# Memory value projection and one key unit in a three-product split, conv steps dealt out anew

## The edit

Units 7 to 15 go to the split form. ScalarE casts the tokens and each unit's weights to fp32r highs, VectorE subtracts to get the lows (those of the weights overwrite the ring slot), and TensorE waits for the low of a unit and takes three products for each plane. A value unit now holds half of the 1024 rows for 256 columns, so that two units fill one bank and ScalarE takes values out in pairs. The 64 conv steps that were left at this point are dealt out in other portions between the subtractions. Units 12 to 15 become split units in the same places, and the waits that counted 16 taken units count 12.

```diff
+        mem_hi = at("mem_hi", [P, KC, N_MEM], h_end, F32R)
+        mem_lo = at("mem_lo", [P, KC, N_MEM], h_end + 8192, F32R)
+        memw_hi = [at("memw_hi%d" % n, [P, 1024], off, F32R) for n, off in enumerate((PA, MIDDLE, MIDDLE + 4096))]
+        memw_lo = [at("memw_lo%d" % n, [P, 1024], raw_off + 4096 * n if n < 3 else f_g_off + 4096 * (n - 3), F32R) for n in range(5)]
...
-                name, first = [x for x in (("w_mk", R_MK), ("w_mv", R_MV)) if x[1] <= n][-1]
-                return by_planes, planes_of(a[name][0], (n - first) * P)
+                if n < R_MV:
+                    return by_planes, planes_of(a["w_mk"][0], (n - R_MK) * P)
+                j, half = divmod(n - R_MV, 2)
+                return (lambda slot: slot[:, :].rearrange("p (k f) -> p k f", k=KH)), \
+                    a["w_mv"][0].rearrange("(k p) f -> p k f", p=P)[:, KH * half:KH * (half + 1), 256 * j:256 * (j + 1)]
...
-        MEM_BANK = [2] + [7] * 4 + [3, 7] * 2 + [3, 2] * 3 + [3]
+        MEM_BANK = [2] + [7] * 4 + [3, 7, 3]
+        MEMV_BANK, MEMV_FREE = (7, 3, 2, 3), (KC - 1, KC, 0, KC + 2)
+        SPLIT_FROM = KC - 1
+        MEM_TAKEN = KC + 4
...
             def mem_product(n, planes):
                 slot = ring1.slot(R_MK + n)
-                if n < KC:
-                    for k in planes:
-                        mm = pe.matmul(ps[:, MEM_BANK[n], 0:N_MEM], slot[:, k * P:(k + 1) * P], mem_t[:, k, :], start=(k == 0), stop=(k == KC - 1))
-                else:
-                    for t in range(2):
-                        for k in planes:
-                            mm = pe.matmul(ps[:, MEM_BANK[n], t * P:(t + 1) * P], mem_t[:, k, t * P:(t + 1) * P], slot[:, k * P:(k + 1) * P],
-                                           start=(k == 0), stop=(k == KC - 1))
+                for k in planes:
+                    mm = pe.matmul(ps[:, MEM_BANK[n], 0:N_MEM], slot[:, k * P:(k + 1) * P], mem_t[:, k, :], start=(k == 0), stop=(k == KC - 1))
                 return mm
 
             def mem_known(n):
@@ -1770,6 +1775,29 @@
             def mem_unit(n):
                 mem_known(n)
                 mem_product(n, range(KC)).then_inc(ring1.used, 1)
+
+            def mem_split_unit(n):
+                pe.wait_ge(memw_low, n - SPLIT_FROM + 3)
+                whi, wlo = memw_hi[(n - SPLIT_FROM) % 3], memw_lo[(R_MK + n) % len(ring_a)]
+                if n < KC:
+                    pe.wait_ge(mk_taken, n - (MEM_BANK[n] != MEM_BANK[n - 1]))
+                    for k in range(KC):
+                        out, w = ps[:, MEM_BANK[n], 0:N_MEM], slice(k * P, (k + 1) * P)
+                        pe.matmul(out, whi[:, w], mem_hi[:, k, :], start=(k == 0), stop=False)
+                        pe.matmul(out, whi[:, w], mem_lo[:, k, :], start=False, stop=False)
+                        mm = pe.matmul(out, wlo[:, w], mem_hi[:, k, :], start=False, stop=(k == KC - 1))
+                else:
+                    j, half = divmod(n - KC, 2)
+                    if half == 0 and MEMV_FREE[j]:
+                        pe.wait_ge(mk_taken, MEMV_FREE[j])
+                    for t in range(2):
+                        for i in range(KH):
+                            k = KH * half + i
+                            out, w, tok = ps[:, MEMV_BANK[j], t * 256:(t + 1) * 256], slice(i * 256, (i + 1) * 256), slice(t * P, (t + 1) * P)
+                            pe.matmul(out, mem_hi[:, k, tok], whi[:, w], start=(k == 0 and t == 0), stop=False, skip_group_check=True)
+                            pe.matmul(out, mem_lo[:, k, tok], whi[:, w], start=False, stop=False, skip_group_check=True)
+                            mm = pe.matmul(out, mem_hi[:, k, tok], wlo[:, w], start=False, stop=(k == KC - 1), skip_group_check=True)
+                mm.then_inc(ring1.used, 1)
...
                     if i in (2, 5):
-                        mem_unit(5 + 2 * d + (i - 2) // 3)
+                        (mem_unit if d == 0 else mem_split_unit)(5 + 2 * d + (i - 2) // 3)
                 d_scores(d)
-            mem_unit(9)
+            mem_split_unit(9)
...
             pe.transpose(ps[0:72, 6, 0:P], mx_pad[:, 0:72], ident).then_inc(d_pe, 1)
-            mem_unit(10)
+            mem_split_unit(10)
             pe.wait_ge(d_dve, 4)
             pe.matmul(ps[:, 6, P:P + 1], nm_row[:, :, :].rearrange("p j q -> p (j q)"), ones[:, 0:1], start=True, stop=True).then_inc(d_pe, 1)
-            mem_unit(11)
+            mem_split_unit(11)
...
-                    m = n - KC
-                    act.activation(mv_n[:, :, m * P:(m + 1) * P], ps[:, MEM_BANK[n], 0:2 * P].rearrange("p (t n) -> p t n", t=2), ACT.Copy).then_inc(mk_taken, 1)
+                    j = (n - KC) // 2
+                    act.activation(mv_n[:, :, j * 256:(j + 1) * 256], ps[:, MEMV_BANK[j], :].rearrange("p (t n) -> p t n", t=2),
+                                   ACT.Copy).then_inc(mk_taken, 1)
+
+            def memw_cast(n):
+                ring1.known(act, R_MK + n)
+                if n == SPLIT_FROM:
+                    act.wait_ge(heads_done, 1)
+                elif n < SPLIT_FROM + 3:
+                    act.wait_ge(ring1.used, R_MK + SPLIT_FROM)
+                    act.wait_ge(memw_low, 2)
+                else:
+                    act.wait_ge(ring1.used, R_MK + n - 2)
+                act.activation(memw_hi[(n - SPLIT_FROM) % 3][:, :], ring1.slot(R_MK + n)[:, :], ACT.Copy).then_inc(memw_high, 1)
...
+                    if d == 0 and i == 2:
+                        act.wait_ge(pv_mm, 4)
+                        for half in range(2):
+                            act.activation(mem_hi[:, KH * half:KH * (half + 1), :], mem_t[:, KH * half:KH * (half + 1), :], ACT.Copy).then_inc(memw_high, 1)
+                        memw_cast(7)
+                    if (d, i) in ((0, 2), (0, 5), (1, 2)):
                         mem_taken(5 + 2 * d + (i - 2) // 3)
+                    for n, at_turn in ((8, (0, 8)), (9, (1, 1)), (10, (1, 5)), (11, (1, 7))):
+                        if (d, i) == at_turn:
+                            memw_cast(n)
             mem_taken(9)
-            mem_taken(10)
+            memw_cast(12)
...
+            memw_cast(13)
             mem_taken(11)
             act.wait_ge(d_pe, 5)
             act.activation(p_tr[:, 0, :], ps[:, 0, :], ACT.Copy).then_inc(dpt_act, 1)
-            mem_taken(12)
+            memw_cast(14)
+            memw_cast(15)
...
+            def mem_lows():
+                for half in range(2):
+                    planes = slice(KH * half, KH * (half + 1))
+                    dve.wait_ge(memw_high, half + 1)
+                    dve.tensor_tensor(mem_lo[:, planes, :], mem_t[:, planes, :], mem_hi[:, planes, :].bitcast(F32), ALU.subtract).then_inc(memw_low, 1)
...
+            def memw_subtract(n):
+                dve.wait_ge(memw_high, n - SPLIT_FROM + 3)
+                dve.tensor_tensor(memw_lo[(R_MK + n) % len(ring_a)][:, :], ring1.slot(R_MK + n)[:, :],
+                                  memw_hi[(n - SPLIT_FROM) % 3][:, :].bitcast(F32), ALU.subtract).then_inc(memw_low, 1)
...
-                        conv_steps(12 if (d, i) in ((0, 1), (0, 5), (1, 2), (1, 4)) else 0)
+                        if (d, i) == (0, 5):
+                            mem_lows()
+                        for n, at_turn in ((7, (0, 7)), (8, (1, 2)), (9, (1, 4))):
+                            if (d, i) == at_turn:
+                                memw_subtract(n)
+                        conv_steps({(0, 1): 12, (0, 5): 4, (0, 7): 3, (1, 2): 6, (1, 4): 6, (1, 8): 6}.get((d, i), 0))
...
-            conv_steps(4 * CONV_WIDTH)
+            memw_subtract(10)
+            conv_steps(5)
...
+            memw_subtract(11)
             dve.wait_ge(d_pe, 2)
             dve.tensor_copy(stat[:, 36:37], ps[:, 6, P:P + 1]).then_inc(d_dve, 1)
+            memw_subtract(12)
+            conv_steps(3)
             dve.wait_ge(dexp_done, 3)
             dve.tensor_reduce(stat[:, 40:41], stat[:, 32:35], AX_X, ALU.add).then_inc(d_dve, 1)
             dve.wait_ge(d_pe, 4)
@@ -2631,9 +2700,13 @@
             dve.reciprocal(stat[:, 41:42], ps[:, 6, 192:193]).then_inc(d_dve, 1)
             dve.wait_ge(d_pe, 6)
             dve.tensor_copy(p_tr[:, 1, :], ps[:, 1, :]).then_inc(d_dve, 1)
+            memw_subtract(13)
+            conv_steps(4 * CONV_WIDTH)
             dve.wait_ge(d_pe, 7)
             dve.wait_ge(d_dve, 8)
             dve.tensor_scalar(o_b[:, :], ps[:, 7, 0:KV_LORA], stat[:, 41:42], None, ALU.mult).then_inc(d_dve, 1)
+            memw_subtract(14)
+            memw_subtract(15)
```

More of the change, by code:

```diff
@@ L1329, in hybrid_layer @@
              "maxima", "exps", "probs_turned", "probs_act", "probs_dve", "values", "sums_known", "sums_spread", "sums_taken", "heads_done"))
+        memw_high, memw_low = sem("memw_high"), sem("memw_low")
         (turned_pe, turned_act, turned_dve, sc_mm, mx_done, d_pe, d_dve, dexp_done, dpt_act, mk_taken, mko_pe, mko_act, mkv_stored, cvs) = (sem(n) for n in (
@@ L1490, in _ @@
```

(25 more changed lines are left out.)

## The computation

```python
def memory_kv(mem, mem_norm, w_mk, w_mv):          # mem (1, 256, 1024), w_mk and w_mv (1024, 1024)
    mn = rmsnorm(mem, mem_norm)
    mk = (mn @ w_mk).reshape(B, N_MEM, MEM_HEADS, MEM_HEAD_DIM)
    mv = (mn @ w_mv).reshape(B, N_MEM, MEM_HEADS, MEM_HEAD_DIM)
    return mk, mv
```

## Where the time went without the edit

| | |
|---|---|
| three runs | 1111.54, 1128.98, 1150.59 us (median 1128.98) |
| profiled execution | 1109.56 us, span 1107.8 us |
| spans of the 8 cores | 1103.3 to 1107.8 us, mean granted TensorE clock 0.993 to 0.998 |
| busy share of the span | TensorE 98%, VectorE 53%, ScalarE 37%, GpSimd 47% |
| shares of the chain that ended last | TensorE 89%, VectorE 6%, DMA 3%, ScalarE 1% |
| lines of the changed products in that chain | L1757 (key units) 3%, L1761 (value units) 3% |

### Its profile

One profiled execution on the slowest core, in us unless ns is written; L12 is line 12 of the kernel. 1 busy time (PEld: TensorE's weight loads), 2 busy tenths in 40 slices (PEclk: granted clock), 3 DMA queues, 4 the chain that ended last, 5 costly groups with the idle time before them and its releaser, 6 DMA issues.

```text
span 1107.8 us, 21466 instructions; the slowest of 8 cores (1103.3 to 1107.8 us)
## 1 busy us (share of the span) xinstructions
PE 1081.4 (98%) x8847; PEld 1047.1 (95%) x8847; DVE 591.2 (53%) x1328; ACT 406.0 (37%) x853; POOL 525.6 (47%) x386
## 2 busy tenths in 40 slices
PE   5999999999999999999999999999999999999997
PEld 5999999999999999998999999998878899899997
DVE  4686454444535536439788788971578712222202
ACT  5763333333333333334344334733543142220001
POOL 1166686776776877769789978620010000000000
PEclk9999999999999999999999999999999999999999
DMA  7111133143143243355754450348075357979960
GB/s 208 49 50 47 58 118 113 58 126 105 58 144 87 71 131 87 93 176 180 226 172 134 134 165 28 97 118 227 1 244 168 91 166 223 298 223 284 301 245 20
DMA packets 134867, 152.99 MB, mean 138 GB/s; under 512 B 4488, under 2 KB 113613, under 8 KB 133234
## 3 DMA queue, kind: packets, MB, share of 16 engines
q1 hardware_dynamic: 134177, 146.82, 43.6%
q0 software_dynamic: 448, 4.72, 1.3%
q10 hardware_dynamic: 146, 0.09, 0.0%
HBM read 131.12 MB, written 19.57 MB: 136 GB/s over the span
## 4 chain that ended last, share of the span: by engine, by line
PE 89%; DVE 6%; DMA 3%; ACT 1%; POOL 1%; issue 1%; SPq 0%; DVEq 0%; POOLq 0%; ACTq 0%
PE ps L865 12%; PE ps L860 12%; PE ps L864 11%; PE ps L2117 7%; PE ps L939 5%; PE ps L943 5%; PE ps L942 5%; PE ps L2133 4%; PE ps L1994 3%; PE ps L1761 3%; PE ps L1757 3%; PE ps L1667 2%; PE ps L820 1%; PE ps L823 1%; PE ps L824 1%; PE ps L1817 1%
## 5 line engine op out<-in xcount | busy, mean ns | idle before, releaser
L860 PE MATMUL ps<-op_hi_S,home_hi 128*128 128x258 f32 x640 | 180.7, 282 | 1.2 <-ACT st_copy L1035 1.2
L865 PE MATMUL ps<-op_hi_S,home_lo 128*128 128x258 f32 x640 | 181.1, 283 | 0.0
L864 PE MATMUL ps<-op_lo_S,home_hi 128*128 128x258 f32 x640 | 180.1, 281 | 0.0
L939 PE MATMUL ps<-g_hi,home_hi 128*128 128x258 f32 x560 | 159.0, 284 | 2.5 <-issue 2.3
L942 PE MATMUL ps<-g_lo,home_hi 128*128 128x258 f32 x560 | 158.7, 283 | 0.0
L943 PE MATMUL ps<-g_hi,home_lo 128*128 128x258 f32 x560 | 158.4, 283 | 0.0
L1142 DVE TENSOR_TENSOR ps<-st_copy,ps 128x258 f32<-128x258 f32 x120 | 50.6, 429 | 186.6 <-PE ps L865 176.2
L865 PE MATMUL ps<-op_hi_A,home_lo 128*128 128x258 f32 x480 | 135.7, 283 | 0.0
L860 PE MATMUL ps<-op_hi_A,home_hi 128*128 128x258 f32 x480 | 135.5, 282 | 0.0
L864 PE MATMUL ps<-op_lo_A,home_hi 128*128 128x258 f32 x480 | 135.4, 282 | 0.0
L1212 POOL TENSOR_TENSOR home_lo<-home_v,home_hi 128x512 fp32r<-128x512 f32 x80 | 106.3, 1338 | 35.3 <-ACT home_hi L950 35.3
(11 more groups left out here) (404 smaller groups left out, 2377.3 us busy)
## 6 DMA issues: line engine op xcount, KB each, us to landing
g_v<-g_keep SPq DMA_DIRECT2D x35, 516.0 KB, 4.3
g_keep<-st SPq DMA_DIRECT2D x10, 1290.0 KB, 6.9
f_raw<-in_ffn_w_gate SPq DMA_DIRECT2D x22, 512.0 KB, 4.8
f_raw<-in_ffn_w_up SPq DMA_DIRECT2D x22, 512.0 KB, 5.1
ring_b<-in_ffn_w_gate SPq DMA_DIRECT2D x11, 1024.0 KB, 6.9
ring_b<-in_ffn_w_up SPq DMA_DIRECT2D x11, 1024.0 KB, 8.2
ring_b<-in_ffn_w_down SPq DMA_DIRECT2D x11, 1024.0 KB, 6.7
f_raw<-in_ffn_w_down SPq DMA_DIRECT2D x12, 512.0 KB, 5.1
```

The source lines that it names most:

```text
L860: mm = pe.matmul(out, w, xhi[:, k, q], start=self.STARTS[unit] and k == 0, stop=False, skip_group_check=True)
L864: pe.matmul(out, w, xlo[:, k, q], start=False, stop=False, skip_group_check=True)
L865: mm = pe.matmul(out, lo, xhi[:, k, q], start=False, stop=self.STOPS[unit] and k == KH - 1, skip_group_check=True)
L939: mm = pe.matmul(out, whi, xhi, start=(p in self.SPAN_STARTS and i == 0), stop=False, skip_group_check=True)
```

## On the chip

Faster: a run takes 0.6% less time than it did.

Over ten runs of each, the kernel with the change takes 0.994 of the time of the one before, with a 95% interval of 0.9925 to 0.9954: about 6.7 of 1110 us (5.1 to 8.3). The medians of all runs are 1113.07 us (1102.85 to 1247.21) against 1120.26 us (1110.16 to 1257.13). They are spread so widely because in part of the executions of every kernel, and in nearly all on the chip of the experiments, some cores were granted a lower TensorE clock (in the traces of the experiments 0.81 from about 960 us on), and the ratio leaves these executions out. The profiled execution took 1103.78 us.

What follows compares the result with a forecast made beforehand. TensorE was taken to bound the kernel around the change, so savings on its nine changed units come off the end: 1109.6 us less 6.8 us saved plus 1 us of small waits, about 1104 us, range 1098 to 1125.

Steps and rivals of the forecast that it cites:

- what the saving was subtracted from: Whole kernel: the forecast sum started from 1109.6 us, took off 6.8 us and added 1 us, giving about 1104 us.
- The wide upper end: Whole kernel: 1125 us, top of the predicted range, said to leave room also for the spread of the runs before.
- The size of the saving: Nine changed units on TensorE: key unit saves 0.6 us, eight value units 0.78 us each, 6.8 us together.
- Small waits of perhaps 1 us: After the change: most of the saving stays, perhaps 1 us lost to small waits; the stage behind is TensorE-bound.
- VectorE hides the lows only because conv steps are pushed behind them: VectorE, 851 to 895 us: busy 28.8 of 44 us, so 13.4 us of subtractions fit only with conv steps pushed back.
- The way to the other side: Nine units: each waits for its 1.2 us cast and 1.2 us subtraction, 22 us added, 6.8 saved, about 1125 us.
- The price of a pass: Changed units on TensorE: 0.12 us per split product, from the first stage's 258-column ones; 24 take 2.87 us.

## Review

### Why the prediction missed although the stage did what it said

The main cause of the outcome: TensorE bounds the stretch from the turned keys to the output projection, and the nine changed units (key unit 7, value units 8 to 15) take 26.1 us on it in place of 32.6 us. These 6.5 us come off the stretch on every core (64.6 to 58.1 us), and the kernel's ratio of 0.994 is 6.7 us.

- **The step that failed: what the saving was subtracted from.** The prediction wrote 1109.6 - 6.8 + 1, about 1104 us. 1109.6 us was the profiled execution; the median of the three runs of before was 1128.98 us, and against it 1104 us reads as 2.2% faster, although the chances put 0.89 on a change within 2%. The measured change is 0.6%. The sum supported 5.8 us, 0.5%, and no more; a time named from one execution was set beside a median that others had pulled up by 19 us. The wide upper end covered that spread; the likeliest time did not.
- **The size of the saving.** A unit of 24 split products was put at 2.87 us; the nine took 2.80 to 3.05 us, mean 2.90, since the first pass behind another step takes up to 0.32 us where the others take 0.12. That makes 6.5 us, not 6.8.
- **Small waits of perhaps 1 us.** This term had no row behind it, and no loss shows: what lies behind the stretch took 190.7 to 192.5 us on the eight cores before and 190.7 to 192.4 us after, in the mean 191.2 us both times. In each kernel three cores wait there for weights of the output projections, 0.5 to 1.5 us, and not the same three. In the profiled execution of the changed kernel the slowest core was the one that waited 1.3 us; that its 1103.78 us lies so close to 1104 is in part luck.
- **VectorE hides the lows only because conv steps are pushed behind them.** This held, and more sharply than it was put. It made the eleven lows in 13.2 us and was busy for 39.1 of the 44 us before 895 us; TensorE waited for none. With the conv steps put back where they were and all else as changed, the stretch took 62.7 us: 4.6 of the 6.5 us were gone. TensorE waited 2.8 us for copies of turned keys, which queued behind lows and conv steps, and 0.7 us for a low. Dealing the steps out anew is therefore not a side matter: without it over two thirds of the gain are lost.
- **The way to the other side, casts and lows in the open at 22 us**, did not come: each low is done, at the latest, while the unit before it is multiplied.
- **The price of a pass.** The prediction carried the pace of the first feed-forward's split passes over to the new units, and it fitted: 0.12 us there, 0.117 us here. What the width does to this price was not in it. A split pass costs nearly the same at 128 columns (0.111 us) and at 256 (0.117 us), but a plain one costs by its columns: 0.112 us at 128 (3.57 us for 32), 0.216 us at 256 (3.46 us for 16). So the new cut of the weights alone, in plain float32, makes half as many passes of nearly twice the length, and the stretch took 63.6 us, 1.0 us less than before. With the split but the old cut into 128 columns, a unit took 5.31 us, against 3.57 us for the plain form and 2.80 us for the whole change, and the stretch took 80.7 us or more. The cut alone gives 1.0 us, the split alone costs time, and together, with the conv steps dealt anew, they give 6.5 us.

The Trainium skill, page "TensorE: Matmul & The Clock Gate", section "LDWEIGHTS (loading the stationary operand)", puts a weight load at its columns divided by 1.2 in nanoseconds, which is 107 ns for 128 columns. Every pass here, plain or split, loads a stationary operand of 128 columns, and the split passes follow one another at 111 ns (128 moving columns) and 117 ns (256), close above that figure; that the load is what bounds them was not tried. The Trainium skill, page "FP8 and Floating Point Precision", section "TensorE Precision Notes", counts four passes for a full float32 product. The trace has two records for one, and two such records of 256 columns took 0.43 us (3.46 us for eight products) against 0.35 us for three split passes.

With one of the three products left out, 72 passes fewer, the stretch fell by 5.7 us instead of the 8.5 that they cost, and VectorE was busy for 24.6 of 26 us while TensorE waited for its lows. So the changed kernel is bound by TensorE, and VectorE is the next bound, which keeps a saving on TensorE of this size from coming off whole.

### What to carry to other kernels

Before a float32 product is split in three, price its passes at the width they will have, in both forms: here three split passes of 256 columns cost less than the plain product (0.35 us against 0.43), and three of 128 columns half as much again (0.33 us against 0.22), so the cut of the operand decides. Work that an engine must do just in time for another goes ahead of work that only has to be finished by the end of the stage. A saving of some microseconds is forecast as a difference or a ratio, and laid on the same statistic that the result will be compared with.

### What the runs showed of the hardware beyond that

In the run with the split and the old cut, the granted clock fell inside the stretch while TensorE had been busy without a gap: on one core 1.00 until 925 us and 0.51 in the mean from there to 935 us, on the other seven 0.50 to 0.59 in the same ten microseconds. 0.50 is 1.2 GHz of 2.4. The changed kernel, with the same split in wide passes, kept 1.00 through the whole stretch on every core. In the run with the conv steps put back, one core of eight fell to 0.60 and 0.55 between 880 and 884 us and was back at 1.00 behind; there TensorE had gaps before it (busy for 3.3 of the 5 us from 875 to 880 us), but on the seven others, with waits of about the same length, the clock stayed at 1.00. What sets it off was not tried.
